# A PEER expert stage on one core: the expert choices of the loop made in seven parts, and the first of them moved ahead of a block of one-hots

**Trace summary.** One profiled execution on the slowest core, in us unless ns is written; L12 is line 12 of the kernel. 1 busy time (PEld: TensorE's weight loads), 2 busy tenths in 40 slices (PEclk: granted clock), 3 DMA queues, 4 the chain that ended last, 5 costly groups with the idle time before them and its releaser, 6 DMA issues. The chain is left out here.

```text
span 3792.7 us, 42327 instructions
## 1 busy us (share of the span) xinstructions
PE 3098.6 (82%) x14243; PEld 2039.9 (54%) x14243; DVE 2631.8 (69%) x4877; ACT 689.3 (18%) x1717; POOL 1225.0 (32%) x951
## 2 busy tenths in 40 slices
PE   7959887887699988998748977788498977977974
PEld 3424774876466555565313454677465654655641
DVE  4786762896677768677775164587677777777687
ACT  1102001144111111111111142124211111111111
POOL 2521000193333334333332010057333433433443
PEclk8979898998899999999869999898799999989987
DMA  6526013023999999999978301303599999999997
GB/s 232 175 70 222 5 46 113 1 100 127 398 402 385 409 381 385 409 379 388 387 297 332 136 2 45 113 23 150 231 401 410 383 383 383 411 380 384 410 380 292
DMA packets 273378, 1000.96 MB, mean 264 GB/s; under 512 B 19886, under 2 KB 87144, under 8 KB 205344
## 3 DMA queue, kind: packets, MB, share of 16 engines
q0 software_dynamic: 78112, 553.68, 36.0%
q1 hardware_dynamic: 132672, 413.41, 28.4%
q10 hardware_dynamic: 62400, 31.46, 2.8%
HBM read 962.80 MB, written 35.68 MB: 263 GB/s over the span
## 5 line engine op out<-in xcount | busy, mean ns | idle before, releaser
L2053 POOL DMA_INDIRECT pages<-in_uv,pages x512 | 816.0, 1594 | 1365.1 <-DVEq L2083 1233.0
L2391 PE MATMUL banks<-h_chan,u_ring 128*128 128x256 f32 x4096 | 961.9, 389 | 210.8 <-ACT h_tok L2262 109.2
L2391 PEld LDWEIGHTS banks<-h_chan,u_ring 128*128 128x128 f32 x4096 | 790.9, 195 | 444.2 <-issue 246.3
L2092 DVE CUSTOM_DVE_ANT_0 pages<-pages,h_tok 128x1024 f32<-128x1024 f32 x512 | 615.5, 1220 | 283.6 <-DMA pages<-in_uv,pages 281.5
L2081 DVE SCALAR_TENSOR_TENSOR gain_row<-pages,gain_row 128x1024 f32<-128x1024 f32 x508 | 652.4, 1284 | 61.0 <-issue 0.5
L2419 PE MATMUL banks<-mod_rows,h_chan 128*128 128x512 f32 x1024 | 473.4, 607 | 43.1 <-DVE h_chan L1923 43.1
L2419 PE MATMUL banks<-mod_rows,h_tok 128*128 128x512 f32 x1024 | 470.1, 603 | 46.1 <-DVE h_tok L1923 46.1
L2039 POOL TENSOR_SCALAR mod_rows<-c_rows,mod_rows 128x128 f32<-128x128 f32 x320 | 281.3, 897 | 286.4 <-ACTq L2229 212.4
L2419 PEld LDWEIGHTS banks<-mod_rows,h_chan 128*128 128x128 f32 x1024 | 198.0, 194 | 252.5 <-issue 246.7
L2419 PEld LDWEIGHTS banks<-mod_rows,h_tok 128*128 128x128 f32 x1024 | 197.2, 193 | 250.6 <-issue 244.7
L2244 ACT ACTIVATE pages<-pages 128x2 f32<-128x2 f32 x256 | 52.0, 203 | 1378.1 <-DVEq L2094 1377.6
(11 more groups left out here) (302 smaller groups left out, 2805.1 us busy)
## 6 DMA issues: line engine op xcount, KB each, us to landing
u_ring<-in_uT SPq DMA_DIRECT2D x256, 512.0 KB, 14.6
mod_rows<-in_uv SPq DMA_DIRECT2D x256, 512.0 KB, 14.8
pages<-in_ada_w SPq DMA_DIRECT2D x16, 2048.0 KB, 7.9
gate_grid<-pages SPq DMA_DIRECT2D x16, 2048.0 KB, 6.3
pages<-in_diff_w_qkv SPq DMA_DIRECT2D x12, 2048.0 KB, 15.9
pages<-in_peer_w_q SPq DMA_DIRECT2D x8, 2048.0 KB, 14.0
mod_rows<-gate_grid ACTq DMA_DIRECT2D x30, 512.0 KB, 33.8
cond<-gate_grid ACTq DMA_DIRECT2D x30, 512.0 KB, 34.4
```

Of the source, the lines that this page charges most:

```text
L2053: pool.indirect_dma_start(core.page(page_of[slot]), None, uv_tab, bass.IndirectOffsetOnAxis(ap=experts[:, at:at + 1], axis=0))\
L2092: dve.tensor_tensor_reduce(out=row_u, in0=row_u, in1=core.h[:, GATHERED[slot // SLOTS], :], scale=1.0, scalar=0.0, op0=ALU.mult, op1=ALU.a ...
L2391: last = pe.matmul(core.psum[:, 4 + i % G_RING, 0:DT], u_tiles[:, i % U_RING, d, :], core.hT[:, d, DENSE_TOKENS], start=(d == 0), stop=(d ...
```

**Timings so far.**

| what | value |
|---|---|
| time, median of 3 (lowest to highest) | 3802.54 us (3797.02 to 3807.08) |
| profiled execution: its own time, and its span | 3794.54 us, 3792.7 us |
| busy share of PE, DVE, ACT, POOL | 82%, 69%, 18%, 32% |
| L2053, gather of a row: count, busy, mean | 512, 816.0 us, 1594 ns |
| L2092, dot product of a slot: count, busy, mean | 512, 615.5 us, 1220 ns |
| L2081, weighted add of a slot: count, busy, mean | 508, 652.4 us, 1284 ns |
| memory traffic over the span | 1000.96 MB, mean 264 GB/s |

**Computes.**

```
s = einsum('thpc,pnc->thpn', q, subkeys)              # two sides of 128 keys a head
s1, i1 = top_k(s[:, :, 0], 16); s2, i2 = top_k(s[:, :, 1], 16)
cand = s1[..., :, None] + s2[..., None, :]            # 256 pairs a head
top_s, top_i = top_k(cand, 16)
e = i1[top_i // 16] * 128 + i2[top_i % 16]
gate = softmax(top_s)
act = gelu(einsum('thkd,td->thk', u_tab[e], h)) * gate
out = einsum('thk,thkd->td', act, v_tab[e])
```

**Modification.** The choice is cut into functions. In the loop, `choose_part` makes one of seven parts after each of seven pairs in turn (the fourth to the tenth of a quarter), and the softmax's sum follows two pairs later. At the stage's start the first gathered choice stands in front of the wait for the second block's turned keys, and GpSimd gathers the first four slots before its one-hots of that block.

```diff
+FIRST_PART, CHOICE_PARTS = 3, 7
...
+    def choose_part(k, part):
+
+        if part < 2:
+            best_sides(k, part * rows // 2, (part + 1) * rows // 2)
+        if part == 2:
+            candidates()
+            best_pairs(0, heads // 2)
+        if part == 3:
+            best_pairs(heads // 2, heads)
+            below_best(k)
+        if part == 4 or part == 5:
+            decode(k, part - 4)
+        if part == 6:
+            name_experts(k)
...
             for n in range(DT // HOT_BATCH):
+                if n * HOT_BATCH == P:
+                    pool.wait_ge(chosen, turn[first_choice] + 1)
+                    for slot in range(EARLY * PAIR):
+                        gather(slot)
...
-            for slot in range(slots):
+            for slot in range(EARLY * PAIR, slots):
...
             def due(p):
 
-                k = p // CHOICE_PAIRS + 1
-                if p % CHOICE_PAIRS == CHOICE_PAIRS // 2 and k < len(GATHERED) * QUARTERS:
-                    choose(first_choice + k)
-                    settle(first_choice + k)
+                k, step = p // CHOICE_PAIRS + 1, p % CHOICE_PAIRS
+                if k < len(GATHERED) * QUARTERS:
+                    if FIRST_PART <= step < FIRST_PART + CHOICE_PARTS:
+                        choose_part(first_choice + k, step - FIRST_PART)
+                    if step == FIRST_PART + CHOICE_PARTS + 1:
+                        settle(first_choice + k)
...
-            dve.wait_ge(turned_read, 2)
-            weighted_hots(P // HOT_BATCH, 2 * P // HOT_BATCH)
             dve.wait_ge(scores_ready, 2 * QUARTERS)
             choose(first_choice)
+            dve.wait_ge(turned_read, 2)
+            weighted_hots(P // HOT_BATCH, P // HOT_BATCH + 2)
             settle(first_choice)
+            weighted_hots(P // HOT_BATCH + 2, 2 * P // HOT_BATCH)
             for p in range(EARLY):
                 pair(p)
                 due(p)
...
-                k = p // CHOICE_PAIRS + 1
-                if p % CHOICE_PAIRS == CHOICE_PAIRS // 2 and k < len(GATHERED) * QUARTERS:
+                k, step = p // CHOICE_PAIRS + 1, p % CHOICE_PAIRS
+                if k < len(GATHERED) * QUARTERS and step == FIRST_PART + CHOICE_PARTS:
                     exps(first_choice + k)
...
                 take_built(g)
                 for kind, i in filler(g):
                     hidden(i)
-            exps(first_choice)
+                if g == BLOCK_BUILDS + 1:
+                    exps(first_choice)
```

More of the change, by code:

```diff
@@ L1737, in by_head, with best_sides, candidates @@
         return ap.rearrange("p (h s) -> p h s", h=heads)
-    def choose(k, between=None):
+    def best_sides(k, first, last):
         b, quarter = k // QUARTERS, k % QUARTERS
-        own = slice(k * slots, (k + 1) * slots)
         scored = scores[:, b, quarter * COLS:(quarter + 1) * COLS]
-        top16(dve, rows_of(scored, rows), rows_of(work, rows), rows_of(best, rows), rows_of(where, rows))
+        views = [rows_of(ap, rows)[first:last] for ap in (scored, work, best, where)]
+        top16(dve, *views)
+    def candidates():
         sides = best.rearrange("p (h m i) -> p h m i", h=heads, m=2)
@@ L1751, in choose, with best_pairs, below_best, decode @@
         dve.drain()
-        if between is not None:
-            between()
-        top16(dve, rows_of(cand, heads), rows_of(work, heads), rows_of(top, heads), rows_of(top_at, heads))
+    def best_pairs(first, last):
+        views = [rows_of(ap, heads)[first:last] for ap in (cand, work, top, top_at)]
+        top16(dve, *views)
+    def below_best(k):
+        own = slice(k * slots, (k + 1) * slots)
         dve.tensor_tensor(by_head(gates[:, own]), by_head(top),
                           by_head(top)[:, :, 0:1].broadcast_to([P, heads, TOPK]), ALU.subtract)
+    def decode(k, m):
@@ L1758, in choose @@
         keys = wheref.rearrange("p (h m i) -> p h m i", h=heads, m=2)
[L1759 to L1775, removed]
@@ L1776, in choose @@
-        if b in GATHERED:
+        into = picked if k // QUARTERS in GATHERED else (firsts(k), seconds(k))
+        if m == 0:
+            dve.tensor_scalar(digit, top_at, 4, None, ALU.logical_shift_right)
+        else:
+            dve.tensor_scalar(digit, top_at, TOPK - 1, None, ALU.bitwise_and)
+        dve.drain()
+        dve.tensor_copy(digitf, digit)
+        dve.drain()
+        dve.tensor_tensor(hot, over(digitf, [P, slots, TOPK], 2), over(iota16, [P, slots, TOPK], 1),
+                          ALU.is_equal)
@@ L1777, in choose, with name_experts @@
+        dve.drain()
+        hot4 = hot.rearrange("p (h s) i -> p h s i", h=heads)
+        dve.tensor_tensor(hot4, hot4, over(keys[:, :, m, :], [P, heads, TOPK, TOPK], 2), ALU.mult)
+        dve.drain()
+        dve.tensor_reduce(into[m], hot, AX.X, ALU.add)
+        dve.drain()
+    def name_experts(k):
+        own = slice(k * slots, (k + 1) * slots)
+        if k // QUARTERS in GATHERED:
             dve.scalar_tensor_tensor(picked[0], picked[0], float(KEYS), picked[1], ALU.mult, ALU.add)
@@ L1781, in choose @@
         dve.drain().then_inc(chosen, 1)
+    def choose(k, between=None):
+        best_sides(k, 0, rows)
+        candidates()
+        if between is not None:
+            between()
+        best_pairs(0, heads)
+        below_best(k)
+        decode(k, 0)
+        decode(k, 1)
+        name_experts(k)
[3 more added lines that the diff above has]
+        if part == 2:
+            candidates()
+            best_pairs(0, heads // 2)
+        if part == 3:
+            best_pairs(heads // 2, heads)
+            below_best(k)
+        if part == 4 or part == 5:
+            decode(k, part - 4)
+        if part == 6:
+            name_experts(k)
     def normalise(k):
@@ L1791, in normalise @@
         return dve.drain()
-    return choose, normalise, iota16
+    return choose, choose_part, normalise, iota16
 def choice_order():
@@ L2031, in _, with gather @@
             pool.wait_ge(columns_set, 1)
+            def gather(slot):
+                at = first_slot + slot
+                pool.indirect_dma_start(core.page(page_of[slot]), None, uv_tab,
+                                        bass.IndirectOffsetOnAxis(ap=experts[:, at:at + 1], axis=0))\
+                    .then_inc(uv_loaded[page_of[slot]], 16)
             for n in range(DT // HOT_BATCH):
+                if n * HOT_BATCH == P:
+                    pool.wait_ge(chosen, turn[first_choice] + 1)
+                    for slot in range(EARLY * PAIR):
+                        gather(slot)
                 if n * HOT_BATCH % P == 0:
@@ L2051, in _ @@
                     pool.wait_ge(gates_ready, TB * QUARTERS)
[L2052 to L2055, removed]
+                gather(slot)
         @block.vector
         def _(dve):
-            choose, normalise, iota16 = selection(core, l, dve, chosen, dense_keys(first_keys), dense_keys(second_keys))
+            choose, choose_part, normalise, iota16 = selection(core, l, dve, chosen, dense_keys(first_keys), dense_keys(second_keys))
             def settle(k):
```

**Predicted.** Memory traffic was taken to bound the gathered stage, with matrix work near its own limit. From 3802.5 us, 38 for the loops and 6 for the starts came off, giving 3758 us, range 3715 to 3800.

**After the run.** The edit saved 1.6% of the run time.

The changed kernel takes 3742.75 us (median, 3740.81 to 3746.5) beside 3804.81 us for the kernel before on the same chip: ratio 0.9842, 95% interval 0.9824 to 0.9859, 62 us less. The profiled executions span 3741.7 and 3792.7 us, 51.0 us apart, as the profiled one of before was among its fastest.

A forecast was written before the change was run, and what follows sets the result against it.

The forecast's parts named there:

- Memory traffic sets the pace; a choice costs about 5 us of it: Gathered stage, both layers: traffic bounds, 410 GB/s without a choice, 383 with one; loss 5 us a choice, 35 a layer.
- During a choice the pages are full and only the expert tiles still stream: Gathered stage, by the time gathers wait during a whole choice: all eight pages full, only expert tiles moving; traffic 383 GB/s.
- VectorE's own load would not stop the parts: Gathered loop: with 2.5 us parts after pairs, VectorE falls behind some 1 us a step at most, absorbed by eight pages.
- The step of a pair: Gathered loop: a step moving 3 MB at 410 GB/s takes about 7.3 us, against 5.0 us of VectorE's pair work.
- 55% of the loss comes back, because the matrix work is near its limit: Gathered loops: matrix work busy 94 of 100 us undisturbed, so 19 us a layer return, 38 in all.
- The start gains 6 us: Stage's start: first choice covers waits, first pairs find rows loaded, second product begins sooner; 3 us a layer, 6 in all.
- The rival that did not happen: Both layers start 12.6 us later behind reloaded gates, VectorE's load keeps traffic at 383 GB/s: 3828 us; slower given 0.09.

**Why the prediction was right in direction and range, and one term too small.**

**The main cause.** The 62 us (3804.8 to 3742.8) come from holes in the memory traffic that each whole choice tore into the loop and that seven parts close. The shortfall of traffic (windows of 5 us under 350 GB/s, counted against 409) fell from 69.2 to 9.3 us over the stretches that hold 13 of the 14 choices, and from 80.0 to 10.3 us with the fourteenth. With the parts alone, and the stage's start put back, the kernel took 3744.6 us; with the start alone, 3800.1 us. Over all kernels the time follows the shortfall of the 13 choices within a few us (the kernels marked * ran on another chip, where the kernel before took 3807.6 us):

| kernel | shortfall, us | time, us |
|---|---|---|
| choice whole, start changed | 70.7 | 3800.1 |
| before | 69.2 | 3804.8 |
| whole, exponential late | 51.0 | 3786.3 |
| two parts, one pair between * | 47.8 | 3785.0 |
| two parts, 14.8 us and the rest * | 46.0 | 3784.1 |
| two parts of 9.5 and 9 us, four pairs between | 10.1 | 3746.6 |
| seven parts | 9.3 | 3742.8 |
| seven parts, start as before | 6.4 | 3744.6 |

**Memory traffic sets the pace; a choice costs about 5 us of it: right.** 69.2 us over 13 choices is 5.3 us each, 80.0 over 14 is 5.7, against 5 assumed; the holes of the 13 measured from 1.7 to 7 us, the fourteenth 11. After the change the traffic averages 403 and 408 GB/s over the two stretches (1000 to 1850 and 2780 to 3640 us) where it had 394 and 391.

**During a choice the pages are full and only the expert tiles still stream: right for the pages, wrong for the traffic.** The forecast had the choice slow the traffic down while it lasted. Measured around the choice of 3061.6 to 3079.6 us, rows and tiles asked for earlier kept memory at 411 to 423 GB/s until 3078, and from 3081 to 3084 us it moved 3 GB/s. In nine of the 13 choices TensorE stopped too, so that no tile was asked for (for 22 us in this one); in the other four tiles did go on being asked for. The size of the loss held because it was read off the mean of a whole window.

**VectorE's own load would not stop the parts: right.** In the second layer the longest wait of a gather for a page is now 7.3 us. In the first it is still 18.0 us, as VectorE waits there up to 13.5 us for gates from memory, which is no load of its own. The step of a pair was put at 7.3 us, and it took 8.1: in the changed kernel the first and the last of the second layer's seven choices in the loop are 96 pairs and 774 us apart. That left VectorE more room than was counted.

**55% of the loss comes back, because the matrix work is near its limit: this step failed.** It made 38 us of the loops' 70. Measured were 38.8 us in the first layer's loop and 38.1 in the second, against 19 forecast for each; about 10 us of them a layer are traffic that the early gathers moved ahead of the loop (an estimate, four rows of 1 MB at 410 GB/s). With the parts alone the whole kernel gained 60 us, 30 a layer, and the shortfall went down from 69.2 to 6.4 us, by 91%. The matrix work was no limit: with the holes closed TensorE still waits for expert tiles, 42.6 us in the first stretch and 89.9 in the second, and its granted clock is 1.00 throughout both, where before it fell to 0.50 in nine of the 13 choices. The 94 busy us of 100 that I took for a limit were read in a window that already moved 410 GB/s. The same window of the changed kernel has 94.3 busy us at 409 GB/s, and 92.2 where the kernel before had a hole: this is what TensorE does at full traffic, and closing the holes asks for no more.

**The start gains 6 us: the size held, 5 us when changed alone (ratio 0.9988, 0.9977 to 0.9999), the reasoning only in part.** I had the second product begin sooner; it begins 9 to 10 us later, since the one-hots, their stores and the reloaded gates are all behind the first choice; the forecast had named 12.6 us for that. (These are single profiled executions: with the start put back, the first layer's second product still came 3 us later than in the kernel before.) What cancels it, as argued from the sizes, is that 4 MB of gathered rows, 10 us of traffic, move ahead of the stage, into a time (870 to 950 us) when the kernel before moved 52 to 208 GB/s. Beside the parts the start adds nothing that can be told: 3744.6 without it, 3742.8 with it.

**How a choice makes the hole.** This is read at one choice of the second layer, from 3061.6 to 3079.6 us. It kept VectorE away for 18.0 us. Everything that asks for data waits for VectorE behind one or two others: GpSimd's gathers for pages it empties, ScalarE's gelu behind the dot products, TensorE behind that gelu or VectorE's gate product, and SyncE's tile loads behind TensorE. All stopped within 3 us (in four other choices TensorE and the tile loads went on, and the gathers stopped). What had been asked for kept memory busy for 17 to 18 us from the moment VectorE left; the next gather went out 4.5 us after it came back, since dot products and one add come first. So an absence is free up to about 17.5 - 4.5 - 2 (from the issue to full traffic) = 11 us, an estimate from these windows. The runs bracket it: pieces of 9.5 and 9 us, four pairs apart, cost at most 4 us in all (3746.6 against 3742.8, ranges that overlap), one of 14.8 us costs 41 (3784.1). By the estimate its hole should be 14.8 - 11 = 4 us, and the one looked at was 3.9. The time did not grow in that way: the whole choice, with ScalarE's exponential as late, cost 43. And what has been asked for since the last absence counts: the same two pieces with one pair between them, which frees only two of eight pages, cost 42 us (3785.0). The limit belongs to this loop's buffers, and to absences of VectorE in which tiles stop too: in the first layer of the changed kernel gathers paused up to 18.0 us and the stretch still had a shortfall of only 7.6 us.

The Trainium skill, "Perfetto Trace Analysis", section Optimizing Scalar/DVE Operations, says that where ScalarE or VectorE "aren't saturated, but are causing bubbles on other engines, breaking up instructions may allow work to be completed sooner". The traces agree, with VectorE 71% busy and holes gone; what was broken up here were groups of instructions, with other engines' work let in between.

**The rival that did not happen.** The forecast's way to a slower kernel had the start cost 12.6 us a layer and the traffic stay at 383 GB/s. The first half occurred at nearly its size, 9 to 10 us a layer; the second did not, as traffic held 409 or 410 GB/s in the windows that had 383.

**Left open.** How much of the hole is ScalarE's place in front of the exponential, and how much TensorE's halved clock while it refills. Moving the exponential late, with the choice whole, gave 14 us of the 57 between the start alone and the full change. The clock's share was not separated: after its 16.5 us of idle TensorE needed 5.89 us for an expert tile that takes 3.62 two tiles later, and the next tile load waits for that.

**What to carry to other kernels.**

Where a bandwidth-bound loop has an engine in it that frees the buffers and also does occasional long work, measure how long the traffic lasts once that engine leaves and how long until it asks again; in this loop work shorter than the difference was free, and longer work opened a hole although the engine had slack on average. Cut to that size (two pieces here, not seven), and put enough ordinary steps between the pieces for the buffers to be asked for again. Look at windows of a few us before giving part of a loss away to the next bottleneck. An engine that is 94% busy in a window where the traffic is already full keeps up with full traffic, so its busy share there is no reason to discount the gain.

**What the hardware showed that I had not expected.**

- The loop's ceiling is flat: 409 or 410 GB/s at a DMA share of 1.02, in stretches with very different engine loads. The Trainium skill, "DMA: Bandwidth & Descriptors", section Where 436 GB/s comes from, puts the ports' ceiling at 435 GB/s and says that between device memory and SBUF a limit of about 358 GB/s a core binds, half of a stack's 716. The measured 410, with one core running, is above that half and below the ports' ceiling, and the measurement decides.
- TensorE's granted clock stood at 1.00 until it stopped at 3064.1 us, was 0.83 on average in 3066 to 3069, and then 0.50, the lower of its two levels (1.2 GHz of 2.4), for some 15 us; the first expert tile after the stall took 5.89 us instead of 3.62. In the four choices in which TensorE hardly stopped the clock stayed at 1.00.
